# Three output projections with both input halves as one 512-column operand of the high weights

**Trace summary.** One profiled execution on the slowest core, in us unless ns is written; L12 is line 12 of the kernel. 1 busy time (PEld: TensorE's weight loads), 2 busy tenths in 40 slices (PEclk: granted clock), 3 DMA queues, 4 the chain that ended last, 5 costly groups with the idle time before them and its releaser, 6 DMA issues.

```text
span 2062.1 us, 37253 instructions
## 1 busy us (share of the span) xinstructions
PE 2020.9 (98%) x13232; PEld 1822.8 (88%) x13232; DVE 1510.2 (73%) x2564; ACT 1122.5 (54%) x1835; POOL 59.8 (3%) x40
## 2 busy tenths in 40 slices
PE   7999899999999999999999999999999999999998
PEld 7999888988888888888888999999999999999998
DVE  5868888867777777777777667776667667957666
ACT  5444537855555555555556555755556555655554
POOL 0000430000000000000000000000000000000000
PEclk9999999999999999999999999999999999999999
DMA  6336532145555555555665555455555555445553
GB/s 215 130 133 210 190 131 90 37 153 186 190 187 188 183 191 188 187 186 185 202 228 176 183 183 184 133 174 184 183 184 183 184 184 184 154 137 177 187 186 110
DMA packets 101464, 353.71 MB, mean 172 GB/s; under 512 B 11392, under 2 KB 16640, under 8 KB 101120
## 3 DMA queue, kind: packets, MB, share of 16 engines
q1 hardware_dynamic: 100944, 350.13, 51.5%
q10 hardware_dynamic: 432, 2.36, 0.3%
HBM read 348.77 MB, written 3.67 MB: 171 GB/s over the span
## 4 chain that ended last, share of the span: by engine, by line
PE 88%; DVE 7%; ACT 3%; issue 1%; DMA 0%; SPq 0%; DVEq 0%; ACTq 0%
PE front L2010 39%; PE acc L2010 34%; PE tile L2010 15%; DVE w_lo L1206 2%; ACT w_hi L714 1%; DVE chosen L1725 0%; ACT G L962 0%; ACT picks_raw L956 0%; ACT h_parts L740 0%; ACT picks_mid L956 0%; DVE rstd L1228 0%; DMA raw<-stream 0%; PE front L2561 0%; DVE cand L1668 0%; DVE x L1388 0%
## 5 line engine op out<-in xcount | busy, mean ns | idle before, releaser
L2010 PE MATMUL front<-h_parts,w_hi 128*128 128x512 f32 (+1 forms) x2432 | 814.0, 384 | 4.9 <-ACT h_parts L740 2.2
L1206 DVE TENSOR_TENSOR w_lo<-raw,w_hi 128x1024 fp32r<-128x1024 f32 x612 | 747.2, 1222 | 80.5 <-ACT w_hi L714 80.0
L714 ACT CAST w_hi<-raw 128x1024 fp32r<-128x1024 f32 x628 | 653.9, 1043 | 139.1 <-PE front L2010 64.0
L2010 PE MATMUL front<-h_parts,w_lo 128*128 128x256 f32 x2272 | 636.2, 281 | 0.0
L2010 PEld LDWEIGHTS front<-h_parts,w_hi 128*128 128x128 f32 x2432 | 448.0, 189 | 100.3 <-issue 2.4
L2010 PEld LDWEIGHTS front<-h_parts,w_lo 128*128 128x128 f32 x2272 | 430.3, 189 | 4.1
L2010 PE MATMUL tile<-h_parts,w_hi 128*128 128x256 f32 x1344 | 250.0, 287 | 5.1 <-DVE w_lo L1206 2.6
L2010 PEld LDWEIGHTS tile<-h_parts,w_hi 128*128 128x128 f32 x1344 | 211.4, 193 | 8.3 <-issue 4.9
L1290 DVE TENSOR_TENSOR scaled<-front,scaled 128x512 f32<-128x512 f32 x76 | 52.5, 691 | 224.8 <-ACT scaled L774 224.8
L2010 PE MATMUL acc<-w_hi,mid_hi 128*128 128x512 f32 x512 | 203.1, 397 | 2.1 <-DVE mid_lo L1314 2.1
L2010 PE MATMUL acc<-w_lo,mid_hi 128*128 128x512 f32 x512 | 201.1, 393 | 0.0
(11 more groups left out here) (324 smaller groups left out, 2517.1 us busy)
## 6 DMA issues: line engine op xcount, KB each, us to landing
raw<-stream SPq DMA_DIRECT2D x632, 512.0 KB, 3.8
early_u<-stream SPq DMA_DIRECT2D x20, 512.0 KB, 3.6
early_activations<-early_out SPq DMA_DIRECT2D x20, 128.0 KB, 3.5
scaled<-early_activations SPq DMA_DIRECT2D x10, 128.0 KB, 3.4
x<-x_t SPq DMA_DIRECT2D x2, 512.0 KB, 5.2
keysT<-keys_t ACTq DMA_DIRECT2D x1, 1024.0 KB, 6.8
attc<-attention_constants ACTq DMA_DIRECT2D x1, 1024.0 KB, 6.1
out_t<-h SPq DMA_DIRECT2D x4, 256.0 KB, 2.5
```

The costliest lines, as they stand in the source:

```text
L714: nc.scalar.copy(w_hi[:, s, :], raw[:, s, :]).then_inc(hi_ready, 1)
L1206: nc.vector.tensor_tensor(w_lo[:, s, :], raw[:, s, :], w_hi[:, s, :].bitcast(F32), ALU.subtract).then_inc(lo_ready, 1)
L2010: return nc.tensor.matmul(out, lhsT, rhs, start=start, stop=stop, **kw)
```

**Timings so far.**

- median of 3 runs: 2063.14 us (2062.16 to 2064.07)
- the profiled execution: 2064.18 us
- its span: 2062.1 us
- PE busy: 98% of the span
- DVE busy: 73%
- ACT busy: 54%
- mean granted TensorE clock: 0.996 of full
- chain that ended last: PE 88%, DVE 7%, ACT 3%, issue 1%

**Reference program.**

```python
x = x + merged @ w_out[l]                                                # first block
return jnp.concatenate([merge_heads(a), p], axis=-1) @ w_out             # even mixer, added to x by the caller
return merge_heads(o) @ w_o                                              # odd mixer, added to x by the caller
```

**Patch.** In the three output projections the matmuls of w_hi by the high input and w_hi by the low input become one of 512 columns, whose result fills both halves of a PSUM bank: high product in half 0, low product in half 1. All eight of these come first, then the eight of w_lo by the high input, added to half 0. The waits for the low input stand ahead of the 512-column matmuls. VectorE adds half 1 to x, waits for that add, and adds half 0. `y_hi` and `y_lo`, which lay side by side already, become views of one tensor.

```diff
-        y_hi = sb("y_hi", A + 13376, [KT, T], F32R)
-        y_lo = sb("y_lo", A + 15424, [KT, T], F32R)
+        y_parts = sb("y_parts", A + 13376, [2, KT, T], F32R)
+        y_hi, y_lo = y_parts[:, 0, :, :], y_parts[:, 1, :, :]
...
                 dve.wait_ge(slab_used, slab_of(name, m) + 1)
+                link(nc.vector.tensor_tensor(x[:, m, :], tile_buf(j, 1), x[:, m, :], ALU.add))
                 nc.vector.tensor_tensor(x[:, m, :], tile_buf(j), x[:, m, :], ALU.add)\
                     .then_inc(tile_read["dve"], 1)
...
                 free_tile(j)
                 wait_slab(n)
+                if name in ("w_out", "even_out", "w_o"):
+                    bank = tile[:, 2 * (j % 2):2 * (j % 2) + 2, :]
+                    both = h_parts if name == "w_out" else y_parts
+                    for k in ks:
+                        if name == "w_out" and i == 0:
+                            pe.wait_ge(merged_lo, k + 1)
+                        if k in parts:
+                            pe.wait_ge(y_lo_ready, parts[k])
+                        mm(bank, w_hi[:, n % RING, k * P:(k + 1) * P], both[:, :, k, :], k == ks[0], False,
+                           skip_group_check=True)
+                    for k in ks:
+                        ins = mm(bank[:, 0, :], w_lo[:, n % RING, k * P:(k + 1) * P], both[:, 0, k, :], False,
+                                 k == ks[-1], skip_group_check=True)
+                    ins.then_inc(slab_used, 1)
+                    return
                 for k in ks:
                     if lows is not None:
                         pe.wait_ge(nh_lo, lows + k + 1)
-                    if name == "w_out" and i == 0:
-                        pe.wait_ge(merged_lo, k + 1)
-                    if k in parts:
-                        pe.wait_ge(y_lo_ready, parts[k])
```

**Estimate beforehand.** It took TensorE to bound `w_out` and a VectorE and ScalarE loop the other two stages; adds 7.2, tile 0 of `even_out` 0.5 and `w_out` 0.3 gave +8.0 us, 2071.2 us, range 2068.7 to 2072.9.

**Effect.** Change in run time: +0.32%.

The changed kernel takes 2070.09 us, median of 7 runs (2067.85 to 2071.21); the one before, run beside it, 2062.99 us (2060.35 to 2065.26). The ratio is 1.0032, 95% interval 1.0021 to 1.0044: slower by 7.1 us (the interval gives 4.3 to 9.1), where 8.0 were forecast.

A forecast was written before the change was run, and what follows sets the result against it.

The forecast's parts named there:

- What bounds: TensorE sets the pace in `w_out`; a serial VectorE and ScalarE loop of 3.14 us a turn in `even_out` and `w_o`.
- pauses of 0.64 + 0.46 us: VectorE's idle time in each loop turn; it comes after the add, moves along with it and absorbs nothing.
- The second add: In `even_out` and `w_o` every tile pays 0.45 us, 3.6 us a stage, 7.2 us in all (bounds 5.4 and 7.7).
- rival 1: The wait in the add is free, each added instruction costs 0.34 us: +6.3 us, 2069.4 us; chance 0.15.
- Hidden in `w_out`: The 0.45 us add fits VectorE's 0.73 us wait for `w_hi` at tiles 0 to 6; tile 7 costs nothing.
- the releaser that the profile named: At tile 7 of `w_out` the profile puts `h_parts`' wait down to the add; if right, 0.45 us more.
- The matmuls: About 0.235 and 0.12 us a pair, against 0.360 a chunk in `w_out`; its tiles 1 to 7 give back 0.37 us.
- Tile 0: More matmuls follow the last low-half wait: `w_out` +0.70 us, `even_out` add 0 0.5 us later, `w_o` hidden.
- The sum: Adds 7.2, tile 0 of `even_out` 0.5, `w_out` 0.3: +8.0 us, 2071.2 us on the median, +0.39%.
- The clock: TensorE's new loop pauses could lower its granted clock at the next stage's start; no price given, forecast then wrong.
- Rival 2: Adds hidden because TensorE's end of tile releases `operand_hi` and the cast: no change, 2064.0 us; chance 0.09.
- Rivals 3 and 4: 3: 512-column matmul streams for clearly less, 2063.7, chance 0.03; 4: more is late, up to +9.7, 2072.8, chance 0.13.

The follow-up runs named there:

- Experiments 2 and 3: Against the kernel before, the changed form in `w_out` alone: 2062.57 us, ratio 0.9999; then in `even_out` and `w_o` alone: 2071.80 us, ratio 1.0045.
- experiment 5: Changed kernel, but in `even_out` and `w_o` ScalarE casts the next slab before `h_parts`, VectorE makes its low part earlier: 2060.08 us, ratio 0.9985 to before.
- experiment 6: Kernel before, old matmuls and one add, with ScalarE's cast and VectorE's slab low part moved earlier in `even_out` and `w_o`: 2058.85 us, ratio 0.9980.
- experiment 4: Changed kernel, but the half-1 add writes to scratch and the next add does not wait for it: 2067.55 us, ratio 1.0025 to before.
- Experiment 7: Changed kernel, but each w_lo matmul follows right behind its 512-column one: 2068.13 us, ratio 1.0027 to the kernel before.

**Why the prediction held, step by step.**

- **What bounds.** That TensorE sets the pace in `w_out` and a closed loop of VectorE and ScalarE does in the other two was read from the chain. Experiments 2 and 3 show the split, and 5 with 6 shows the cause: in another order the same work costs 0.8 us in place of 8.0. The pauses of 0.64 + 0.46 us that the prediction gives to each turn are those of every second one; the argument does not hang on it.
- **The second add, 0.45 us, 7.2 in all.** Measured 0.45 apart and 3.60 a turn; 8 x 0.45 = 3.6 in `w_o` where the stage lost 3.65. Of it 0.34 is the instruction and 0.11 the wait (experiment 4), so rival 1, with the Trainium skill's rule, falls.
- **Hidden in `w_out`.** Held, tile 7 included. Choosing the DMA issue over the releaser that the profile named was right.
- **The matmuls.** Mis-sized: 0.353 a pair, taken from the feed-forward stage, where `w_out` ran 0.349 grouped (a tile of 2.79) and 0.346 interleaved. Tiles 1 to 7 of `w_out` gave back about 0.6 us in place of 0.37, which is why the stage came out at +0.17 and not +0.33.
- **Tile 0.** `w_out`: by starts the stall is the 0.7 us expected (chunk 7 was due at 195.95 + 7 x 0.235 = 197.60 and started at 198.32). `even_out`: 0.62 late where 0.5 was worked out. Mis-sized in both is the first 512-column matmul behind a wait: the next matmul starts 198.65 - 198.32 = 0.33 us after it, not 0.235, and in `even_out` the two behind the last low half take 0.58 us (1346.74 to 1347.32) where 0.47 was summed. `w_o`: hidden. Experiment 7 takes the loss away in `w_out` and `even_out`.
- **The sum.** 8.0 against 8.1 by stages and 7.1 by the medians. It is closer than its terms, since what tile 0 cost more and what the other tiles of `w_out` gave back more nearly cancel.
- **The clock.** The drop that would have made the forecast wrong did not come: granted 1.00 in both loops and in the 20 us behind each.
- **Rival 2** named its own condition, ScalarE's cast not released through the add. It did not hold in the changed kernel; experiment 5 made it hold, with `h_parts` still behind the add, and the loss of the loop vanished. Rivals 3 and 4 had their marks absent: a 512-column matmul stayed at 0.23 us (205.48 - 205.25 in experiment 7), the DMA's cover held.

Beyond the prediction two expectations were off: the gain of the open loop (3.4 us for 2.6), and the effect of grouping on the cadence. Not settled is why pairs run at 0.353 in the feed-forward stage and in tile 0 of `w_out`, and at 0.346 in its other tiles.

**What to carry to other kernels.**

A pause of an engine covers added work only if it does not itself wait, through others, for the instruction to which the work is added; follow the chain once around before spending the pause. Where a chain goes round between two engines, look first for a link that is there by program order alone: here a cast stood behind an unrelated wait, and moving it was worth more than all the matmul work. When a wait is moved or matmuls are regrouped at a stage's first tile, count what still comes after the last wait.

**What the runs showed that I had not expected.**

One wide and one narrow matmul (512 + 256 columns) in place of three narrow ones of the same 768 columns saved 0.36 - 0.346 = 0.014 us a chunk in `w_out`, with the clock granted in full. In `w_o` it saved nothing: three narrow ones took 0.351 us a chunk there (experiment 6) and a grouped pair 0.350 (experiment 5). In these stages the count of matmuls hardly matters, their columns do. And a stretch with no changed instruction took from 1123.7 (experiment 5) to 1127.8 us (experiment 6) in the traces, more than most edits here were worth, while the stages of interest repeated to 0.05 us. The difference goes with the granted clock behind TensorE's pauses in that stretch: no drop in the trace of experiment 5, and 0.66 and 0.83 in two stretches of 10 us in that of experiment 6, as in the first trace of the kernel before.
